# Token-form opening units and a shared x update in a two-layer decoder trunk

### Which function is being tuned?

```python
for layer in range(2):
    h = rmsnorm(x, norm_pre_mix[layer])
    if layer == 0: y = gmlp_dilated_layer(h, ...)        # h @ (2048 x 5120), two mixers, @ (2048 x 2048)
    else:          y = stick_breaking_layer(h, ...)      # h @ (2048 x 6144), attention,  @ (2048 x 2048)
    x = x + rmsnorm(y, norm_post_mix[layer])
    h = rmsnorm(x, norm_pre_ffn[layer])
    y = square(relu(h @ ffn_w1)) @ ffn_w2                # 2048 x 8192, 8192 x 2048
    x = x + rmsnorm(y, norm_post_ffn[layer])
```

### What was edited?

At k = 1, 2, 3 the first unit runs its first four ticks for token block 0 and then for token block 1, in token form, and its last four in token form for both. Of the eight quarters (512 columns of one token block) of the x update VectorE does three and GpSimd five, each with two instructions, a scaling in place and an addition. Two pairs of transposes of x move into the last unit of the stage before. At k = 2 the first unit is now that of v (it was that of q). At k = 1, 3 the first unit's hidden tile comes out by tokens and is transposed back on TensorE in the next unit (`first_hidden`). The squares of x go behind the first unit's fifth to eighth ticks, and the transposes of the norm's scale into the second unit. The diff, cut to its core:

```diff
+X_VECTOR = [(0, 0), (1, 0), (1, 1)]
+X_POOL = [(0, 1), (0, 2), (0, 3), (1, 2), (1, 3)]
+OPENING = 4
+SCALE_BANK = [4, 0, 6, 0]
+FILL0, FILL = 8, 12
...
-            for layer in range(LAYERS):
-                for cols in (rs_y0, rs_y1, rs_x):
-                    power(cols)
-                pool.wait_ge(s_xupd, 2 * X_PARTS * (2 * layer + 1))
-                nc.gpsimd.memset(y_sb[:, :, :], 0.0).then_inc(s_y0, 1)
-                for cols in (rs_y0, rs_y1, rs_x) if layer == 0 else (rs_y0, rs_y1):
-                    power(cols)
+            def update_x(k, i):
+                b, part = X_POOL[i]
+                pool.wait_ge(s_pow, powers_y[b])
+                if part == X_PARTS - 1:
+                    pool.wait_ge(s_yl, 2 * k - 1 + b)
+                cols = slice(part * D // X_PARTS, (part + 1) * D // X_PARTS)
+                nc.gpsimd.tensor_scalar(y_sb[:, b, cols], y_sb[:, b, cols], rst[:, 2 + b:3 + b], None, ALU.mult
+                                        ).then_inc(s_scaled, 1)
+                pool.wait_ge(s_scaled, len(X_POOL) * (k - 1) + i + 1)
+                nc.gpsimd.tensor_tensor(x_sb[:, b, cols], x_sb[:, b, cols], y_sb[:, b, cols], ALU.add
+                                        ).then_inc(s_xpool, 1)
+            powers_y = [0, 0]
+            for k in range(1, 2 * LAYERS + 1):
+                power(rs_y0)
+                powers_y[0] = done
+                if k < 2 * LAYERS:
+                    update_x(k, 0)
+                    update_x(k, 1)
+                power(rs_y1)
+                powers_y[1] = done
+                if k < 2 * LAYERS:
+                    for i in range(2, len(X_POOL)):
+                        update_x(k, i)
+                    power(rs_x)
+                if k % 2:
+                    pool.wait_ge(s_xupd, len(X_VECTOR) * k)
+                    pool.wait_ge(s_xpool, len(X_POOL) * k)
+                    nc.gpsimd.memset(y_sb[:, :, :], 0.0).then_inc(s_y0, 1)
...
+            def open_hi(k, j, b):
+                act.wait_ge(s_tr, filled(k) + OPENING * b + j + 1)
+                for i in range(2):
+                    kt = 2 * j + i
+                    last = nc.scalar.activation(act_hi[:, kt, b * P:(b + 1) * P],
+                                                ps[:, opened(j), i * T + b * P:i * T + (b + 1) * P], ACT.Copy,
+                                                scale=gpre[:, k * KT + kt:k * KT + kt + 1])
+                last.then_inc(s_ehi, 1)
...
+            def first_unit(k, u, post):
+                for t in range(TICKS):
+                    conv_at(u, t)
+                    if t < 4:
+                        late_hi(k, OPENING + t)
+                    else:
+                        squares_x_half(k, t - 4)
+                post()
+                conv(u + 1, 4)
...
                             conv(u, 1)
+                            open_hi(k, 0, 0)
+                            open_hi(k, 1, 0)
                         else:
-                            squares_x_half(k, 0)
-                            squares_x_half(k, 1)
-                            fill(k, u)
+                            open_hi(k, 2, 0)
+                            conv(u, 2)
+                            open_hi(k, 3, 0)
+                            conv(u, 3)
+                            for j in range(OPENING):
+                                open_hi(k, j, 1)
...
                 take(0, 0)
                 power = mean_y(0)
                 take(0, 1)
-                update_x(k, 0, power, range(X_PARTS))
-                if k in (1, 3):
-                    conv(u, 0)
+                if k == 4:
+                    dve.wait_ge(s_xpool, 3 * len(X_POOL))
+                    update_x(k, 0, power, range(X_PARTS))
+                    take(1, 0)
+                    power = mean_y(1)
+                    take(1, 1)
+                    dve.sem_inc(post_done, 1)
+                    update_x(k, 1, power, range(X_PARTS))
+                    return
+                conv(u, 0)
+                update_x(k, 0, power, (0,))
+                conv(u, 1)
+                open_lo(k, 0, 0)
                 take(1, 0)
+                open_lo(k, 1, 0)
                 power = mean_y(1)
                 take(1, 1)
                 dve.sem_inc(post_done, 1)
-                if k == 4:
-                    update_x(k, 1, power, range(X_PARTS))
-                    return
-                update_x(k, 1, power, range(2))
-                if k == 2:
-                    conv(u, 0)
-                evacuate(k, 0)
-                update_x(k, 1, power, range(2, X_PARTS))
-                fill(k, u)
+                open_lo(k, 2, 0)
+                update_x(k, 1, power, (0,))
+                conv(u, 2)
+                open_lo(k, 3, 0)
+                update_x(k, 1, power, (1,))
+                conv(u, 3)
+                for j in range(OPENING):
+                    open_lo(k, j, 1)
...
+                relu_tok = relu_t[:, :, :].rearrange("p h t -> p (h t)").rearrange("p (b n) -> p b n", b=TB)
+                def first_relu():
+                    unit_finished(u0)
+                    for b in range(TB):
+                        last = nc.vector.tensor_scalar(relu_tok[:, b, :], ps[:, 2 + b, :], 0.0, rst[:, 6 + b:7 + b],
+                                                       ALU.max, ALU.mult)
+                    last.then_inc(f_relu, 1)
+                def first_hid_lo():
+                    dve.wait_ge(f_hi, f0 + 1)
+                    nc.vector.tensor_tensor(hid_lo[:, 0:4, :], bank2_tiles(0), hid_hi[:, 0:4, :].bitcast(F32),
+                                            ALU.subtract).then_inc(post_done, 1)
...
                 for b in range(TB):
                     for s in range(4, TICKS):
                         if b == 0:
                             pe.wait_ge(lo_ready, 8 * u + s + 1)
+                        if k < 4 and b == 1 and s == TICKS - 1:
+                            pe.wait_ge(post_done, u)
+                            open_transposes(k, 0, (0, 1))
                         for i in range(2):
                             kt = 2 * s + i
...
-            def transposes(k, u):
-                def updated(b, j):
-                    pe.wait_ge(s_xupd, 2 * X_PARTS * (k - 1) + X_PARTS * b + j // 2 + 1)
-                pe.wait_ge(post_done, u - 1)
-                for j in (2, 3, 4, 5):
-                    if j % 2 == 0:
-                        updated(0, j)
-                    transpose_pair(j, 0)
-                pe.wait_ge(post_done, u)
-                for j in (0, 1):
-                    transpose_pair(j, 0)
-                for j in range(4):
-                    if j % 2 == 0:
-                        updated(1, j)
-                    transpose_pair(j, 1).then_inc(s_tr, 1)
-            def late_transposes(k, s):
-                if k == 0:
-                    pairs = (0, 1) if s == 0 else (s + 1,) if s < 7 else ()
-                    if s in (0, 1, 3):
-                        pe.wait_ge(s_x[(s + 1) // 2], 16)
+            def updated(k, b, part):
+                if (b, part) in X_VECTOR:
+                    pe.wait_ge(s_xupd, len(X_VECTOR) * (k - 1) + X_VECTOR.index((b, part)) + 1)
                 else:
-                    pairs = {1: (4, 5, 6), 2: (7,)}.get(s, ())
-                    if s == 1:
-                        pe.wait_ge(s_xupd, 2 * X_PARTS * k)
+                    pe.wait_ge(s_xpool, len(X_POOL) * (k - 1) + X_POOL.index((b, part)) + 1)
+            def open_transposes(k, b, pairs):
+                updated(k, b, pairs[0] // 2)
+                for j in pairs:
+                    transpose_pair(j, b, opened(j)).then_inc(s_tr, 1)
+            def first_unit(k, u, buf):
+                base = filled(k)
+                open_transposes(k, 0, (2, 3))
+                for b in range(TB):
+                    for s in range(OPENING):
+                        if (b, s) in ((0, 3), (1, 0)):
+                            open_transposes(k, 1, (0, 1) if b == 0 else (2, 3))
+                        dst, tok = ps[:, 2 * buf + b, :], slice(b * P, (b + 1) * P)
+                        pe.wait_ge(hi_ready, 8 * u + s + 1)
+                        pe.wait_ge(s_ehi, base + OPENING * b + s + 1)
+                        for i in range(2):
+                            mm(dst, act_hi[:, 2 * s + i, tok], w_hi[:, s, i, :], s == 0 and i == 0, False)
+                        pe.wait_ge(s_elo, base + OPENING * b + s + 1)
+                        for i in range(2):
+                            mm(dst, act_lo[:, 2 * s + i, tok], w_hi[:, s, i, :], False, False)
+                        pe.wait_ge(lo_ready, 8 * u + s + 1)
+                        for i in range(2):
+                            last = mm(dst, act_hi[:, 2 * s + i, tok], w_lo[:, s, i, :], False, False)
+                        if b == 1:
+                            last.then_inc(pe_ticks, 1)
+                            late_pair(k, OPENING + s)
+                for s in range(OPENING, TICKS):
```

(172 more changed lines are left out.)

48 lines of the change are left out of this document (24 added, 24 removed).

### Where does the old version spend its time?

How to read it: one execution, slowest core, us unless ns; L and a number is a source line. 1 busy time by engine, 2 the same in 40 slices (tenths; PEclk the granted TensorE clock), 3 DMA queues, 4 the chain that set the end, 5 groups by cost and what they waited for, 6 DMA issues and landing times. The chain is left out here.

```text
span 2183.2 us, 30401 instructions
## 1 busy us (share of the span) xinstructions
PE 2159.4 (99%) x11978; PEld 1887.9 (86%) x11978; DVE 1236.5 (57%) x1187; ACT 1016.0 (47%) x1097; POOL 18.7 (1%) x22
## 2 busy tenths in 40 slices
PE   9999999999999999999999999999999999999998
PEld 7999888888888888888899999888888888888886
DVE  5566567555554555555655545566545645554555
ACT  5444345543443443454535545554434534443543
POOL 0000000000000000000000000000000000000000
PEclk9999999999999999999999999999999999999999
DMA  8555554566556556655464555555556565656553
GB/s 299 198 169 171 201 173 155 178 208 192 186 188 192 184 192 212 192 192 193 146 194 162 173 173 178 171 158 185 195 192 193 173 209 175 198 192 210 189 193 116
DMA packets 202767, 406.72 MB, mean 186 GB/s; under 512 B 6400, under 2 KB 7744, under 8 KB 202176
## 3 DMA queue, kind: packets, MB, share of 16 engines
q1 hardware_dynamic: 202272, 405.37, 56.5%
q10 hardware_dynamic: 416, 0.23, 0.0%
HBM read 403.47 MB, written 2.10 MB: 186 GB/s over the span
## 5 line engine op out<-in xcount | busy, mean ns | idle before, releaser
L652 DVE TENSOR_TENSOR w_lo<-w_raw,w_hi 128x1024 fp32r<-128x1024 f32 x752 | 914.1, 1225 | 832.9 <-ACT w_hi L357 822.6
L357 ACT ACTIVATE w_hi<-w_raw 128x1024 fp32r<-128x1024 f32 x752 | 789.5, 1059 | 999.3 <-PE ps L1061 994.0
L1061 PE MATMUL ps<-act_pair,w_hi 128*128 128x256 f32 (+1 forms) x3968 | 856.4, 337 | 2.9 <-issue 2.1
L1061 PEld LDWEIGHTS ps<-act_pair,w_hi 128*128 128x128 f32 x3968 | 666.3, 191 | 66.4 <-issue 3.7
L1061 PE MATMUL ps<-act_pair,w_lo 128*128 128x256 f32 x2944 | 558.3, 283 | 0.0
L1061 PE MATMUL ps<-w_hi,hid_hi 128*128 128x512 f32 x1280 | 499.9, 391 | 0.0
L1061 PE MATMUL ps<-w_hi,hid_lo 128*128 128x512 f32 x1280 | 498.1, 389 | 0.0
L1061 PE MATMUL ps<-w_lo,hid_hi 128*128 128x512 f32 x1280 | 498.0, 389 | 0.0
L1061 PEld LDWEIGHTS ps<-act_pair,w_lo 128*128 128x128 f32 x2944 | 458.6, 191 | 18.7
L1061 PEld LDWEIGHTS ps<-w_hi,hid_lo 128*128 128x128 f32 x1280 | 240.2, 188 | 50.2
L1061 PEld LDWEIGHTS ps<-w_lo,hid_hi 128*128 128x128 f32 x1280 | 240.3, 188 | 49.3
(11 more groups left out here) (106 smaller groups left out, 556.9 us busy)
## 6 DMA issues: line engine op xcount, KB each, us to landing
w_raw<-in_ffn_w_dram SPq DMA_DIRECT2D x256, 1024.0 KB, 5.2
w_raw<-in_sb_w_in_dram SPq DMA_DIRECT2D x48, 1024.0 KB, 5.1
w_raw<-in_ab_w_in_dram SPq DMA_DIRECT2D x39, 1024.0 KB, 5.1
w_raw<-in_ab_w_out_dram SPq DMA_DIRECT2D x16, 1024.0 KB, 5.1
w_raw<-in_sb_w_out_dram SPq DMA_DIRECT2D x16, 1024.0 KB, 5.1
gpost<-in_norm_post_mix_dram SPq DMA_DIRECT2D x2, 1024.0 KB, 7.0
gpost<-in_norm_post_ffn_dram SPq DMA_DIRECT2D x2, 1024.0 KB, 6.8
out_dram<-x_sb SPq DMA_DIRECT2D x3, 512.0 KB, 2.7
```

Of the source, the lines that this page charges most:

```text
L357: nc.scalar.activation(w_hi[:, t % RING, :, :], w_raw[:, t // 2, h:h + 2, :], ACT.Copy).then_inc(hi_ready, 1)
L652: nc.vector.tensor_tensor(w_lo[:, t % RING, :, :], w_raw[:, t // 2, h:h + 2, :], w_hi[:, t % RING, :, :].bitcast(F32), ALU.subtract).then_ ...
L1061: return nc.tensor.matmul(dst, lhsT, rhs, start=start, stop=stop, skip_group_check=True)
```

### How long did it take before?

| what | before |
|---|---|
| time, median of 3 runs | 2183.41 us (2183.03 to 2183.72) |
| profiled execution, its time | 2185.09 us |
| profiled execution, its span | 2183.2 us |
| TensorE matmul busy | 2159.4 us (99%) |
| VectorE busy | 1236.5 us (57%) |
| ScalarE busy | 1016.0 us (47%) |
| GpSimd busy | 18.7 us (1%) |
| DMA, share of 16 engines | 56.5% for the queue that carries the weights |

### What did the forecast say?

TensorE was taken to bound the kernel; gains of 1.3 us at each FFN and 3.8 at the mixer, 6.4 in all, some likely lost to GpSimd, gave 2178.5 us, range 2173 to 2185.

### Faster or slower?

About level: a run takes 0.48% more time than it did.

The changed kernel takes 2194.18 us (median of 5 runs, 2193.82 to 2195.52), against 2183.41 us before: a ratio of 1.0048, 95% interval 1.0036 to 1.0060. It is slower, by 10.8 us, where 4.9 us of gain was forecast. The profiled execution took 2195.52 us, its span is 2193.8 us.

A forecast was written before the change was run, and what follows sets the result against it.

The forecast's parts named there:

- a new wait of "some 1.2 us": Second unit's second tick: scale transposes stall some 1.2 us, since the last square of x needs a weight conversion.
- GpSimd's share, "needed late": GpSimd's ten two-step quarters of the x update: slower per column but needed late; some gain likely lost, no size given.
- the strongest way to the other side: GpSimd and VectorE compete for buffers, TensorE waits in the first eight half ticks: 4 us more per opening, 2189 us.
- The gain of the token-form opening: Roughly 1.3 us gained at each FFN and 3.8 us at the mixer, 6.4 us in all.
- 3.5 of gaps: At each opening, TensorE's idle gaps, about 3.5 us, can mostly be filled by starting the first token block early.
- 1.3 of cheaper ticks: Ticks of 12 token matmuls cost about 2.7 us against 2.9, 1.3 us less over a unit; before the mixer only moved.
- less 1.1, 1.2 and 1.5: Costs: hidden-tile transposes before each FFN, 1.1 us; scale-transpose stall, 1.2; TensorE waits on VectorE's conversions and evacuations in first ticks, 1.5.

### Why was the prediction wrong?

**The main cause of the loss.** GpSimd's zeroing of y (3.51 us) and VectorE's two scalings for the norm start together, and the scalings then take 3.57 us instead of 0.48. The collision is old; the change moved it. Before, it fell into the first unit, where TensorE lost 1.34 us to it; now the scalings come after the first unit's end and the second unit's second tick needs them, so TensorE idles 4.39 us before each FFN and then runs some microseconds at the 1.2 GHz level. With the zeroing moved ahead of the norm's power and nothing else, the kernel took 2183.36 us, 10.8 us less than the change's 2194.18 us (6.2 us of waits, 4.0 us at the lower clock behind them, 0.5 us at the mixer); with the zeroing left and only the scalings rewritten with two tensor inputs, 2184.46 us. Both show it.

**The step that failed: a new wait of "some 1.2 us".** The forecast had the scale transposes stall 1.2 us in the second unit, because the last square of x must wait for a weight conversion that itself waits for the first unit's end. That chain is right: with the zeroing out of the way the stall is 1.30 us. But 1.2 us leaves no room for scalings of 3.57 us, which the trace of before shows; only the 1.34 us that TensorE waited behind them was read, as a gap to be filled. The term was 3.2 us too small at each FFN, and the low clock behind the longer idle time, 1.3 us at one FFN and 2.7 us at the other, was not in the sum.

**A second step that failed: GpSimd's share, "needed late".** The forecast left 1.5 us for it, from 6.4 us of gain to 4.9. Its quarters (five at each opening, in ten instructions) come in time, as forecast: TensorE waited 0.2 us for them in all. But they hold VectorE up, whose own three quarters went from 0.75 to between 1.18 and 1.76 us and are needed at once. With all eight quarters back on VectorE and the zeroing late the kernel took 2187.25 us, 6.9 us less than the change. The forecast named such a competition as the strongest way to the other side, at 4 us an opening; with the zeroing early it measures 2.1, 2.6 and 2.1 us (the stages with and without GpSimd's share). The change uses GpSimd to relieve VectorE, and VectorE gets slower by it.

**The gain of the token-form opening: the number was met, in part by luck.** Forecast were 1.3 us at each FFN and 3.8 at the mixer, 6.4 us in all, before anything lost to GpSimd. The forecast's own terms give less: 1.0 us at an FFN (3.5 of gaps and 1.3 of cheaper ticks, less 1.1, 1.2 and 1.5) and 2.0 at the mixer (3.5 less 1.5). With both costs taken out the kernel took 2176.60 us, 6.8 less than before, and the stages are shorter than before's by 1.6, 3.8 and 1.6 us. At the FFNs, though, that gain is not the opening's own: in the kernel before, moving the zeroing alone gave 2179.69 us and the same FFN stages (713.94 and 713.93 us, against 713.92 and 713.94). That kernel also took 2.0 us less at the mixer, where nothing of it was edited and TensorE's longest wait is the same (1.76 us): there the clock stayed at 1.00, where the trace of before has 0.63 and 0.68. Against that kernel only the mixer stage is shorter, by 1.8 us; this is what the runs show of the opening itself.

**What the two engines contend for** is told by the forms. A one-tensor TENSOR_SCALAR from SBUF lasts as long as the zeroing, the same scaling with two tensors takes 0.61 us beside it, and the subtraction of two SBUF tensors that makes the weights' low part, started inside the early zeroing, took its usual 1.21 us; yet the x update, also of two SBUF tensors, is held up by GpSimd's scalings and additions, which read. The Trainium skill, page "SBUF — State Buffer", section "Who interferes with whom", states this rule: "A DVE instruction with two SBUF inputs contends with a GpSimd instruction that reads SBUF, not with one that only writes it", while a `tensor_scalar` whose operands meet that mode's conditions can enter a mode that takes the ports shared with GpSimd, and whoever starts first makes the other wait for the whole instruction. The runs agree on which forms collide (3.57 and 1.76 us) and which do not (0.61 and 1.21 us). On the wait for the whole instruction they agree only in part. The scalings beside the zeroing end 0.15 us after it, but one of VectorE's quarters in the change, started behind a scaling on GpSimd, ended before it:

```profile
351.81 1.58 POOL L367 TENSOR_SCALAR y_sb<-y_sb,rst 128x512 f32<-128x512 f32 x1
351.86 1.18 DVE L784 SCALAR_TENSOR_TENSOR x_sb<-y_sb,rst,x_sb 128x512 f32<-128x512 f32 x1
```

The profile's spans on GpSimd are rough, so these rows do not settle how the hold-up is shared out.

**Open**: why the clock fell at the mixer in the trace of before and not in that of the same kernel with its zeroing early, and what GpSimd's share would cost with its scaling and addition as one instruction; neither was tried.

### What carries over to other kernels?

Before an instruction is moved onto the path that ends last, look up what it took in the trace, not what its size suggests: a short VectorE instruction that starts and ends with a long one of GpSimd was probably held up (here 3.57 us instead of 0.48), and off the path nobody sees it. Work handed to GpSimd is not free for VectorE: lay it where VectorE reads PSUM (its 0.68 us multiplication from PSUM kept that time beside GpSimd's addition) or has nothing urgent, and choose the form of the VectorE instructions beside it. Beside the zeroing, which only writes, two tensor inputs instead of one took 0.61 instead of 3.57 us, for 0.13 us more than the one-tensor form undisturbed; beside GpSimd's reading instructions the two-input x update is itself held up.

### What did the runs show of the hardware that was not expected?

GpSimd's scaling of a quarter (one tensor, 128 x 512) took longer than its addition of two tensors: in the timeline after 1.56 to 1.58 us where it was not held up, against 1.29 to 1.30 us; beside VectorE's two-tensor work it took up to 3.06 us. So the two engines hold each other up both ways. Behind each idle time of 4.4 us TensorE's clock fell to the 1.2 GHz level for a few microseconds, and what that cost differed: 1.3 and 2.7 us in the change, 2.4 and 2.7 us in the kernel with all of the x update on VectorE. Behind the idle times of 1.3 us, with the zeroing early, it stayed at 1.00.
